# Norm factor from untransposed rows by ScalarE's accumulator, and a third gemm strip (K of head 0) beside V's two, spread between the ada blocks

## The chip, the cores and the metric

One NeuronCore of one Trainium2 chip. The time is the device time of one execution in microseconds (us). The engines of the core work side by side, each with its own list of instructions, and wait for each other by semaphores: TensorE (PE) multiplies, VectorE (DVE) and ScalarE (ACT) work on elements, GpSimd (POOL) does small jobs and starts some transfers, SyncE (SP) starts most transfers. In every listing L12 is line 12 of the kernel.

## The reference, cut to what matters

One inference step of two layers, for a prompt of 256 tokens and 8 sequences of 8 tokens (T = 320 together), in fp32. The change lies in the beginning of layer 0:

```python
def rmsnorm(x, g):
    return x * lax.rsqrt(jnp.mean(x * x, axis=-1, keepdims=True) + EPS) * g

cs = jax.nn.silu(c)                        # one row for each sequence: 9
for i in range(DEPTH):
    mod = cs @ ada_w[i] + ada_b[i]         # ada_w[i]: 2048 x 12288
    sh1, sc1, g1, sh2, sc2, g2 = jnp.split(mod, N_ADA, axis=-1)
    h = rmsnorm(x, norm_mix_g[i]) * (1.0 + sc1[:, None]) + sh1[:, None]
    if i % 2 == 0:
        q, k, v, g = split(h @ ret_w_in[0])   # 8 heads of q 256, k 256, v 512, g 512
        q, k = rope(q, pos), rope(k, pos) * 256 ** -0.5
        ...                                   # retention with states, group norm, gate, w_out
    else:
        ...                                   # pooling mixer
    x = x + g1[:, None] * out
    h = rmsnorm(x, norm_ffn_g[i]) * (1.0 + sc2[:, None]) + sh2[:, None]
    x = x + g2[:, None] * swiglu(h, ffn_w_in[i], ffn_w_out[i])
```

## The kernel before, in words

**Gemm blocks.** A product h @ w is made in *strips* of 256 output columns, a strip in four *gemm blocks* of 512 rows (k = 0..3). A gemm block is 512 KB of weights. SyncE loads it into one of four `raw` slots (`load`, L338), ScalarE rounds it to `w_hi` (`split`, L617), VectorE subtracts to get `w_lo` (L908), and TensorE does the three products w_hi h_hi, w_hi h_lo, w_lo h_hi (24 matmuls of 128 x 320: four chunks of rows, two halves of the columns, three products; L1443). h is held in the same way as `h_hi` and `h_lo`, transposed (features on the partitions).

**Ada blocks.** mod comes from 512 KB blocks of ada_w, each multiplied by silu(c) with eight matmuls into one bank of PSUM. The first 64 of them (`pre_block` b, L1560) give the shift and scale that h needs. They have six slots, e = b % 6, lent from other tiles (in the listings sb_vT, sb_v_s, sb_v_tok, sb_o_s and two pieces of sb_big); SyncE's load of block b waits until block b - 6 is used (`load_pre`, L378). Eight blocks make an ada strip. A finished strip is copied by ScalarE (`copy_pre`, L716), folded by TensorE into a feature-wise form (`fold_pre`, L1564, 8 matmuls) and added to the bias by VectorE (`mod_pre`, L1066). The strips alternate between two PSUM banks (`pre_bank`). Strips 2q and 2q+1 give what is needed to make h for features 4q to 4q+3 of 16 (VectorE and ScalarE `first_group(q)`, ScalarE's rounding L733, VectorE's low part L1084), which counts `h_ready`. Gemm blocks with k = q wait for `h_ready` q+1.

**The norm factor.** x is turned by TensorE in eight steps (`turn_x`), one before each of the ada blocks 4 to 11, and copied to X by VectorE. ScalarE then squares X (`first_square`, L739), VectorE adds four features at a time (`first_sum`, L1090), TensorE adds over the partitions with one-column matmuls (`sum_squares`, L1616), VectorE, GpSimd and TensorE (`spread_rstd`, L1624) make the factor of each token and spread it, and VectorE multiplies (`times_rstd`, L1121).

**The first stage.** What TensorE does between ada blocks stands in a dictionary by hand (`beside`, L1630): the eight gemm blocks of V's two strips of head 0 (`FIRST`, L60), the folds and the norm. The engines' lists of SyncE, ScalarE and VectorE follow the same order, each written out by hand. Behind it come the strips of K and Q (`lap16(ada=True)`), then those of the gate G, then the next heads. Through the first heads, two *ring ada blocks* (L1456, for the later modulations) stand behind each two gemm blocks; they are loaded into the `raw` ring itself, in an order that `ring_places` (L151) gives. A load into a ring slot waits until what lay there is used: a gemm block until VectorE has split it, an ada block until TensorE has read it. SyncE issues the loads in order, so one that waits holds those behind it. `finish_k` (VectorE, L1155 to L1175) rotates K by the cos/sin table once its strip is done. GpSimd loads a piece of the recurrent state (L498) when gemm block 13 is done.

Of the kernel before, what the change touches and what calls it, by code (L numbers as in the profile page):

```python
# [41 lines left out]
H = 8  # L42
# [17 lines left out]
FIRST = [(j, k) for k in range(4) for j in range(2)]  # L60
# [90 lines left out]
def ring_places():  # L151

    head, none = [True] * 4 + [False] * 2, [False] * 2
    halves = none + [True] * 4 + (head + none) * (HEAD_GROUPS - 1) + none * 4 * (H - HEAD_GROUPS) + none
    halves += none * 2 * (1 + 3 * FF_STEPS)
    place, owed = 0, 0
    gemms, adas = [], [None] * PRE_BLOCKS  # L160
    for n, ada in enumerate(halves):
        for k in range(4):
            gemms.append(place)
            place += 1
            if k % 2:
                adas += range(place, place + owed)
                place += owed
                owed = 2 * int(ada)
    return gemms, adas


def decoder_step(nc, a, o):

    with ExitStack() as ctx:
# [3 lines left out]
        def sem(name):  # L178
# [67 lines left out]
                        v_tok[:, :, :].rearrange("p c t -> p (c t)"))])  # L246
        squares = {n: [silu_g[:, 2 * i:2 * i + 2, :] for i in range(2)] for n in (1, 2, 4)}
# [33 lines left out]
        pre_bank = [adab, mbank[0]]  # L281
# [52 lines left out]
        def _(sp):  # L334
# [74 lines left out]
            load_k16(w_in, [KCOL, QCOL], ada=True)  # L409
# [65 lines left out]
        def _(pool):  # L475
# [11 lines left out]
            pool.dma_start(decay[:, :], a["decay"][0]).then_inc(decay_in, 16)  # L487
# [14 lines left out]
            def add_squares(n, s):  # L502

                pool.wait_ge(n_sq, 8 * n - 4 + s + 1)
                if s > 1:
                    pool.wait_ge(n_part, 6 * n - 2 + s - 1)
# [3 lines left out]
            pool.wait_ge(h_ready, 4)  # L510
            for n in range(4):
# [76 lines left out]
        def _(act):  # L588
# [18 lines left out]
            act.dma_start(table[:, C_COS:], a["table"][:, C_COS:]).then_inc(const_in, 16)  # L607
# [22 lines left out]
            def lap(posts, copy=False, ahead=0):  # L630

                for k in range(8):
# [83 lines left out]
            def copy_pre(n):  # L716
# [4 lines left out]
                A(ada_sb[:, :], pre_bank[n % 2][:, 0:BN], ACT.Copy).then_inc(pre_copied, 1)  # L721
# [13 lines left out]
            def first_square(q):  # L735

                for i in range(2):
                    act.wait_ge(pair_free[i], q + 1)
                A(scratch[:, 4 * q:4 * q + 4, :], X[:, 4 * q:4 * q + 4, :], ACT.Square).then_inc(n_sq, 1)  # L739

            act.wait_ge(x_turned, 8)
            first_square(0)
            copy_pre(0)
            first_square(1), first_square(2), first_square(3)
            copy_pre(1)
            split(), split()
            copy_pre(2)
            first_group(0)
            copy_pre(3)
            split(), split()  # L750
            first_group(1)
            copy_pre(4)
            split(), split()
            copy_pre(5)
            first_group(2)
            copy_pre(6)
            split(), split()
            copy_pre(7)
            first_group(3)
# [62 lines left out]
            lap({2: [lambda: finish_v(0)], 3: [lambda: finish_v(1)]})  # L822
# [66 lines left out]
        def _(dve):  # L889
# [35 lines left out]
            def lap(posts, ahead=0):  # L925

                for k in range(8):
# [14 lines left out]
            def factor_of_tokens(n, banks):  # L942
                dve.wait_ge(n_ss, n + 1)
# [114 lines left out]
            def mod_pre(n):  # L1058
# [42 lines left out]
            for s in range(8):  # L1101
                dve.wait_ge(x_turned, s + 1)
                V.tensor_copy(X[:, 2 * s:2 * s + 2, :], pair[s % 2][:, :, 0:T]).then_inc(pair_free[s % 2], 1)
            settle()
            first_sum(0)
            mod_pre(0)
            first_sum(1), first_sum(2), first_sum(3)
            dve.wait_ge(n_ss, 1)
            for t, rows in enumerate((P, P, NS * TS)):
                last = V.tensor_scalar(var[0:rows, t:t + 1], mbank[2][0:rows, P + t:P + t + 1], 1.0 / D, EPS, ALU.mult, ALU.add)  # L1110
            last.then_inc(n_var, 1)
            mod_pre(1)
# [3 lines left out]
            last.then_inc(n_diag, 1)  # L1116
            dve.wait_ge(n_rb, 1)
            rb = mbank[1][:, 0:T].unsqueeze(1).broadcast_to([P, 4, T])

            def times_rstd(q):  # L1120
                V.tensor_tensor(scratch[:, 4 * q:4 * q + 4, :], X[:, 4 * q:4 * q + 4, :], rb, ALU.mult).then_inc(n_xr, 1)  # L1121

            times_rstd(0)
            first_group(0)
            times_rstd(1), times_rstd(2), times_rstd(3)
            first_low(0)
            mod_pre(2)
            split(), split()
            mod_pre(3)
            first_group(1)  # L1130
            split(), split()
            first_low(1)
# [798 lines left out]
```

## Time and profile before

| | |
|---|---|
| median of 3 runs | 3355.7 us (3355.3, 3355.7, 3360.75) |
| profiled execution, span | 3354.4 us (the record holds no other time of this execution) |
| TensorE busy | 3267.7 us, 97% of the span |
| VectorE, ScalarE, GpSimd busy | 1720.1, 1073.4, 135.4 us |

The span runs from the first to the last instruction that the profiler saw. Busy times are sums over the whole span. The stage that the change touches is the first 200 us of it. A row of a timeline gives the start, the time, the engine, line, operation, out<-in and count, and in brackets how long the engine was idle before it and what released it. A row of the chain gives the start, the time and what stood there; a row of windows the busy time of each engine in the window, the clock that TensorE was granted (1.00 is the full one), the share of DMA time and the GB/s.

### The profile page before, as it was taken

The numbers are of one execution on the slowest core, as the hardware profiler recorded it, in microseconds if no ns is written. First come the engines' busy times: TensorE is split into PE (matmuls) and PEld (weight loads), VectorE is DVE, ScalarE is ACT, GpSimd is POOL, SyncE is SP. The second block draws the span as 40 slices with busy tenths as digits, with TensorE's granted clock in tenths as the row PEclk, the third lists the DMA queues.
The fourth block names the chain that finished last, engine by engine and source line by source line (L and its number), as shares of the span: only waits on it lengthen the run. The fifth ranks groups of instructions, "written<-read, shape, count | busy, mean of one in ns | idle before, by whom it ended". The sixth has DMA issues, their size and how long they took to land.

```text
span 3354.4 us, 54503 instructions
## 1 busy us (share of the span) xinstructions
PE 3267.7 (97%) x23627; PEld 3065.3 (91%) x23627; DVE 1720.1 (51%) x2670; ACT 1073.4 (32%) x1286; POOL 135.4 (4%) x174
## 2 busy tenths in 40 slices
PE   7899999999999989999999999998899999999999
PEld 4788898989899878999999999998799999999998
DVE  4335464545746675444444444446845555555555
ACT  2232322322233323232333323334433333333334
POOL 0000000000000020000000000002200000000001
PEclk7999999999999999999999999998899999999999
DMA  9885867768666567776777776773244444444443
GB/s 331 278 279 192 276 211 261 231 222 279 205 194 214 170 227 271 277 238 233 243 253 248 243 248 230 254 244 109 89 151 151 151 148 149 150 151 151 151 148 111
DMA packets 505009, 701.14 MB, mean 209 GB/s; under 512 B 21150, under 2 KB 427103, under 8 KB 504442
## 3 DMA queue, kind: packets, MB, share of 16 engines
q1 hardware_dynamic: 483136, 619.26, 55.4%
q0 software_dynamic: 20544, 75.02, 7.0%
q8 instruction: 186, 3.05, 0.4%
q10 hardware_dynamic: 1090, 3.39, 0.3%
q14 instruction: 53, 0.43, 0.0%
HBM read 656.11 MB, written 41.48 MB: 208 GB/s over the span
## 4 chain that ended last, share of the span: by engine, by line
PE 92%; DVE 4%; DMA 2%; ACT 1%; issue 0%; POOL 0%; ACTq 0%; SPq 0%; DVEq 0%; POOLq 0%
PE pair L1443 80%; PE adab L1456 4%; PE m L1422 1%; DMA sb_raw<-in_ada_w 1%; PE m L1672 1%; PE m L1708 1%; DVE sb_w_lo L908 1%; DMA sb_o_s<-in_ada_w 1%; DVE sb_big L1254 1%; PE pair L1422 0%; DVE sb_X L1026 0%; PE adab L1560 0%; PE m L1734 0%; PE m L1560 0%; DVE sb_silu_g L1369 0%
## 5 line engine op out<-in xcount | busy, mean ns | idle before, releaser
L908 DVE TENSOR_TENSOR sb_w_lo<-sb_raw,sb_w_hi 128x1024 fp32r<-128x1024 f32 x792 | 966.3, 1223 | 1168.3 <-ACT sb_w_hi L617 1162.0
L617 ACT ACTIVATE sb_w_hi<-sb_raw 128x1024 fp32r<-128x1024 f32 x792 | 838.1, 1060 | 1891.3 <-PE pair L1443 1607.1
L1443 PE MATMUL pair<-sb_h_hi,sb_w_hi 128*128 128x320 f32 x4480 | 1043.1, 314 | 17.9 <-DVE sb_h_lo L1007 7.3
L1443 PE MATMUL pair<-sb_h_lo,sb_w_hi 128*128 128x320 f32 x4480 | 1026.0, 310 | 0.0
L1443 PE MATMUL pair<-sb_h_hi,sb_w_lo 128*128 128x320 f32 x4480 | 1025.2, 310 | 0.0
L1443 PEld LDWEIGHTS pair<-sb_h_hi,sb_w_hi 128*128 128x128 f32 x4480 | 751.8, 189 | 49.5 <-issue 39.0
L1443 PEld LDWEIGHTS pair<-sb_h_lo,sb_w_hi 128*128 128x128 f32 x4480 | 755.0, 189 | 0.0
L1443 PEld LDWEIGHTS pair<-sb_h_hi,sb_w_lo 128*128 128x128 f32 x4480 | 753.5, 189 | 0.0
L1443 PE MATMUL pair<-sb_y_hi,sb_w_hi 128*128 128x320 f32 x1840 | 424.6, 312 | 2.9 <-DVE sb_y_lo L1242 2.9
L1443 PE MATMUL pair<-sb_y_hi,sb_w_lo 128*128 128x320 f32 x1840 | 419.3, 309 | 0.0
L1443 PE MATMUL pair<-sb_y_lo,sb_w_hi 128*128 128x320 f32 x1840 | 419.1, 309 | 0.0
L1443 PEld LDWEIGHTS pair<-sb_y_hi,sb_w_hi 128*128 128x128 f32 x1840 | 306.0, 188 | 15.5 <-issue 7.5
L1443 PEld LDWEIGHTS pair<-sb_y_lo,sb_w_hi 128*128 128x128 f32 x1840 | 307.7, 188 | 0.0
L1443 PEld LDWEIGHTS pair<-sb_y_hi,sb_w_lo 128*128 128x128 f32 x1840 | 307.5, 188 | 0.0
L1026 DVE SCALAR_TENSOR_TENSOR sb_X<-pair,sb_mod,sb_X 128x256 f32<-128x256 f32 x302 | 132.3, 479 | 130.3 <-PE pair L1443 128.2
L1026 DVE SCALAR_TENSOR_TENSOR sb_X<-pair,sb_big,sb_X 128x256 f32<-128x256 f32 x174 | 76.2, 479 | 91.7 <-PE pair L1443 91.5
L508 POOL TENSOR_TENSOR sb_rot<-sb_silu_g 128x640 f32<-128x640 f32 x3 | 5.2, 1723 | 1957.7 <-ACT sb_silu_g L660 1957.7
L1456 PE MATMUL adab<-sb_big,sb_csT 128*32 128x256 f32 x1392 | 83.5, 380 | 0.0
L805 ACT ACTIVATE sb_y_hi<-sb_rot 128x640 fp32r<-128x640 f32 x58 | 42.8, 738 | 123.8 <-DVE sb_rot L1325 90.3
L1038 DVE TENSOR_TENSOR sb_X<-sb_X,sb_sample_tmp 128x128 f32<-128x128 f32 x248 | 74.7, 301 | 8.6
L1242 DVE TENSOR_TENSOR sb_y_lo<-sb_rot,sb_y_hi 128x640 fp32r<-128x640 f32 x58 | 47.9, 825 | 47.9 <-ACT sb_y_hi L805 47.9
L1254 DVE SCALAR_TENSOR_TENSOR sb_big<-sb_big,sb_table,m 128x512 f32<-128x512 f32 x96 | 65.8, 740 | 11.2 <-PE adab L1734 11.2
(272 smaller groups left out, 1507.9 us busy)
## 6 DMA issues: line engine op xcount, KB each, us to landing
sb_raw<-in_ffn_w_in SPq DMA_DIRECT2D x352, 512.0 KB, 3.6
sb_big<-in_ada_w SPq DMA_DIRECT2D x194, 512.0 KB, 4.8
sb_raw<-in_ret_w_in SPq DMA_DIRECT2D x192, 512.0 KB, 5.8
sb_raw<-in_ffn_w_out SPq DMA_DIRECT2D x176, 512.0 KB, 3.5
sb_raw<-in_ada_w SPq DMA_DIRECT2D x96, 512.0 KB, 5.3
sb_big<-in_state_ret POOLq DMA_DIRECT2D x32, 1024.0 KB, 8.3
sb_raw<-in_ret_w_out SPq DMA_DIRECT2D x64, 512.0 KB, 4.3
out_state_ret_sample<-sb_big POOLq DMA_DIRECT2D x32, 1024.0 KB, 5.9
```

Of the source, the lines that this page charges most:

```text
L617: A(w_hi[s][:, :, :], raw[slot][:, :, :], ACT.Copy).then_inc(hi_done, 1)
L805: A(hi[:, 2 * j:2 * j + 2, :], y[:, :, :], ACT.Copy).then_inc(y_rounded, 1)
L908: V.tensor_tensor(w_lo[s][:, :, :], raw[slot][:, :, :], w_hi[s][:, :, :].bitcast(F32), ALU.subtract)\
L1026: V.scalar_tensor_tensor(X[:, 2 * s + c, 0:TP], src[c][:, 0:TP], gate[:, chunk + 2 * s + c, 0:1], X[:, 2 * s + c, 0:TP], ALU.mult, ALU.add)
L1038: V.tensor_tensor(x, x, sample_tmp[:, j, :, :], ALU.add).then_inc(pair_free[j], 1)
L1242: V.tensor_tensor(lo[:, 2 * j:2 * j + 2, :], y[:, :, :], hi[:, 2 * j:2 * j + 2, :].bitcast(F32), ALU.subtract).then_inc(signal, 1)
L1254: last = V.scalar_tensor_tensor(s, s, by, four[j][:, :], ALU.mult, ALU.add)
L1422: return nc.tensor.transpose(out, src, ident[0:rows, 0:rows])
L1443: ins = MM(to[m], w[s][:, k, P * m:P * m + P], x[:, c, :], start=first and k == 0 and n == 0, stop=last and k == BK - 1 and n == 2)
L1456: ins = MM(adab[KPAD * j:KPAD * j + KPAD, 0:BN], csT[:, k, :], block[:, BN * j:BN * j + BN], start=k == 0, stop=k == DC - 1)
L1672: ins = MM(mbank[2][:, :], k_tok[:, t, P * d:P * d + P], v_tok[:, t, :], start=t == 0, stop=t == 1)
L1708: ins = MM(mbank[r][KPAD * j:KPAD * j + KPAD, :], q_s[:, d, 4 * r + j, :], state[:, r, d, j, :], start=False, stop=d == 1, skip_group_chec ...
```

## The change

The norm factor now comes from x as it was loaded, with tokens on the partitions: ScalarE squares the three tiles of rows (128, 128 and 64 tokens by 2048) and its accumulator gives the sum of each row. `spread_rstd` moves from block 28 to the last steps of turning x. FIRST has three strips, V's two and K of head 0, the third into the spare halves of two PSUM banks; their twelve gemm blocks stand behind ada blocks by `gemm_at`, and the last four behind the last fold. SyncE loads three of them behind each of ada blocks 15, 31, 47 and 63. All ada strips share one bank. The Q strip then stands alone, with four ring ada blocks behind Q1 and four behind Q3. The table of cos and sin and the first decay are loaded later, the one by ScalarE, the other by GpSimd. The diff, cut:

```diff
-FIRST = [(j, k) for k in range(4) for j in range(2)]
+FIRST_STRIPS, SPARE = 3, 2
+FIRST = [(j, k) for k in range(4) for j in range(FIRST_STRIPS)]
...
+    strips = [0] * FIRST_STRIPS + [2] + [1] * 2 + (head + none) * (HEAD_GROUPS - 1) + ...
...
+        row_sums = stats[:, 0, 0:3]
+        row_squares = [...]
-        pre_bank = [adab, mbank[0]]
...
             def load_first(g):
-                load_block(block_of(w_in, 512 * k, VCOL + BN * j))
+                load_block(block_of(w_in, 512 * k, (VCOL, VCOL + BN, KCOL)[j]))
             for b in range(PRE_BLOCKS):
                 load_pre(b)
-                if b in (19, 31, 47, 55):
-                    g = 2 * (19, 31, 47, 55).index(b)
-                    load_first(g)
-                    load_first(g + 1)
-            load_k16(w_in, [KCOL, QCOL], ada=True)
+                if b % 16 == 15:
+                    for j in range(FIRST_STRIPS):
+                        load_first(b // 16 * FIRST_STRIPS + j)
+            for k in range(4):
+                load_block(block_of(w_in, 512 * k, QCOL), ada=2)
...
             # GpSimd
-            pool.dma_start(decay[:, :], a["decay"][0]).then_inc(decay_in, 16)
...
             pool.wait_ge(h_ready, 4)
+            pool.dma_start(decay[:, :], a["decay"][0]).then_inc(decay_in, 16)
...
             # ScalarE
-            act.dma_start(table[:, C_COS:], a["table"][:, C_COS:]).then_inc(const_in, 16)
...
-            first_square(0)
-            copy_pre(0)
-            first_square(1), first_square(2), first_square(3)
...
+            def square_rows(t):
+                rows = P if t < 2 else NS * TS
+                A(row_squares[t][0:rows, :], x_rows[0:rows, t, :], ACT.Square,
+                  accum_out=row_sums[0:rows, t:t + 1]).then_inc(n_sq, 1 if t < 2 else 2)
+            act.wait_ge(x_in, 48)
+            square_rows(0), square_rows(1), square_rows(2)
+            for q in range(4):
+                copy_pre(2 * q), copy_pre(2 * q + 1)
+                split()
+                first_group(q)
+                split(), split()
+                if q == 1:
+                    act.dma_start(table[:, C_COS:], a["table"][:, C_COS:]).then_inc(const_in, 16)
...
-            lap({2: [lambda: finish_v(0)], 3: [lambda: finish_v(1)]})
+            lap({1: [lambda: finish_v(0)], 2: [lambda: finish_v(1)]}, blocks=4)
...
             # VectorE
+            for q in range(4):
+                times_rstd(q)
+            for q in range(4):
+                mod_pre(2 * q), mod_pre(2 * q + 1)
+                first_group(q)
+                split()
+                first_low(q)
+                split(), split()
...
-            lap({6: [finish_k]})
+            lap({2: [finish_k]}, blocks=4)
...
             # TensorE
-                if i == 0 and n >= 2:
-                    pe_.wait_ge(pre_copied, n - 1)
+                if i == 0 and n:
+                    pe_.wait_ge(pre_copied, n)
...
             for s in range(8):
                 turn_x(s)
                 pre_block(4 + s)
-            beside = {13: lambda: fold_pre(0), 21: lambda: fold_pre(1), 25: sum_squares, 28: spread_rstd,
-                      29: lambda: fold_pre(2), 35: lambda: (fold_pre(3), first_gemm(0)), 37: lambda: first_gemm(1),
-                      41: lambda: first_gemm(2), 43: lambda: fold_pre(4), 45: lambda: first_gemm(3),
-                      51: lambda: fold_pre(5), 55: lambda: (first_gemm(4), fold_pre(6))}
+                if s == 6:
+                    spread_rstd()
+            fold_at = {8 * n + 8: n for n in range(8)}
+            gemm_at = {19: 0, 23: 1, 27: 2, 35: 3, 39: 4, 43: 5, 51: 6, 55: 7}
             for b in range(12, PRE_BLOCKS):
                 pre_block(b)
-                if b in beside:
-                    beside[b]()
+                if b == 13:
+                    fold_pre(0)
+                elif b in fold_at:
+                    fold_pre(fold_at[b])
+                if b in gemm_at:
+                    first_gemm(gemm_at[b])
             fold_pre(7)
-            first_gemm(5)
+            for n in range(8, 4 * FIRST_STRIPS):
+                first_gemm(n)
             C.n["ada"] = PRE_BLOCKS
-            first_gemm(6)
-            first_gemm(7)
...
-            lap16(ada=True)
+            for k in range(4):
+                gemm(range(4 * k, 4 * k + 4), k == 0, k == 3)
+                if k % 2:
+                    for _ in range(4):
+                        ada_of_ring()
             lap16(ada=True)
```

On TensorE, the place of the first gemm block. Before, it stands behind ada block 35 and fold 3 (adab is the bank of the ada strip, pair that of V's first strip):

```order
L1560 MATMUL adab<-sb_o_s,sb_csT 32x256 [waits pre_in3]
L1560 MATMUL adab<-sb_o_s,sb_csT 32x256 x3
L1560 MATMUL adab<-sb_big,sb_csT 32x256 [waits pre_in4]
L1560 MATMUL adab<-sb_big,sb_csT 32x256 x3
L1560 MATMUL adab<-sb_big,sb_csT 32x256 [waits pre_in5]
L1560 MATMUL adab<-sb_big,sb_csT 32x256 x3
L1572 MATMUL m<-sb_table,sb_ada_sb 128x9 [waits mod_dve,pre_copied]
L1572 MATMUL m<-sb_table,sb_ada_sb 128x9 x3
L1443 MATMUL pair<-sb_h_hi,sb_w_hi 128x320 [waits lo_done,pair_free0,h_ready]
```

Now it stands behind ada block 19, three blocks behind fold 1:

```order
L1550 MATMUL m<-sb_table,sb_ada_sb 128x9 [waits mod_dve,pre_copied]
L1550 MATMUL m<-sb_table,sb_ada_sb 128x9 x3
L1538 MATMUL adab<-sb_big,sb_csT 32x256 [waits pre_in5]
L1538 MATMUL adab<-sb_big,sb_csT 32x256 x3
L1538 MATMUL adab<-sb_vT,sb_csT 32x256 [waits pre_in0]
L1538 MATMUL adab<-sb_vT,sb_csT 32x256 x3
L1538 MATMUL adab<-sb_v_s,sb_csT 32x256 [waits pre_in1]
L1538 MATMUL adab<-sb_v_s,sb_csT 32x256 x3
L1421 MATMUL pair<-sb_h_hi,sb_w_hi 128x320 [waits lo_done,pair_free0,h_ready]
```

The gemm block moved 16 ada blocks forward. It needs the h of strips 0 and 1, which fold 1 completes: before, two more folds lie between that fold and the gemm block, now three ada blocks.

On SyncE, the loads behind the last ada block (sb_o_s, L388; with the numbers of the raw slots). Before, K's four gemm blocks follow (raw0 to raw3), then two ring ada blocks and two gemm blocks of Q in turn:

```order
L388 DMA sb_o_s<-in_ada_w 128x2x512
L345 DMA sb_raw0<-in_ret_w_in 128x4x256
L345 DMA sb_raw1<-in_ret_w_in 128x4x256
L345 DMA sb_raw2<-in_ret_w_in 128x4x256
L345 DMA sb_raw3<-in_ret_w_in 128x4x256
L345 DMA sb_raw0<-in_ada_w 128x1024
L345 DMA sb_raw1<-in_ada_w 128x1024
L345 DMA sb_raw2<-in_ret_w_in 128x4x256
L345 DMA sb_raw3<-in_ret_w_in 128x4x256
L345 DMA sb_raw0<-in_ada_w 128x1024
L345 DMA sb_raw1<-in_ada_w 128x1024
L345 DMA sb_raw2<-in_ret_w_in 128x4x256
```

Now three gemm blocks with k = 3 follow the last ada block (L390), then Q's four, then four ring ada blocks:

```order
L390 DMA sb_o_s<-in_ada_w 128x2x512
L347 DMA sb_raw1<-in_ret_w_in 128x4x256
L347 DMA sb_raw2<-in_ret_w_in 128x4x256
L347 DMA sb_raw3<-in_ret_w_in 128x4x256
L347 DMA sb_raw0<-in_ret_w_in 128x4x256
L347 DMA sb_raw1<-in_ret_w_in 128x4x256
L347 DMA sb_raw2<-in_ret_w_in 128x4x256
L347 DMA sb_raw3<-in_ret_w_in 128x4x256
L347 DMA sb_raw0<-in_ada_w 128x1024
L347 DMA sb_raw1<-in_ada_w 128x1024
L347 DMA sb_raw2<-in_ada_w 128x1024
L347 DMA sb_raw3<-in_ada_w 128x1024
```

Four ring ada blocks now stand in a row, the fourth in the slot (raw3) that held Q3.

On VectorE, the instructions around K's rotation (L1155 before, L1133 now), from the last low part of h on. Before, seven gemm blocks are split (sb_w_lo) between the two:

```order
L1084 TENSOR_TENSOR sb_h_lo<-sb_big,sb_h_hi 128x1280 [waits n_hi]
L908 TENSOR_TENSOR sb_w_lo<-sb_raw,sb_w_hi 128x1024 [waits hi_done,const_in]
L908 TENSOR_TENSOR sb_w_lo<-sb_raw,sb_w_hi 128x1024 [waits hi_done] x6
L1155 SCALAR_TENSOR_TENSOR sb_rot<-pair,sb_table 128x320 [waits gemm_done,lo_done]
L1156 SCALAR_TENSOR_TENSOR sb_rot<-pair,sb_table 128x320
```

Now five stand there, and the rotation reads the spare bank:

```order
L1075 TENSOR_TENSOR sb_h_lo<-sb_big,sb_h_hi 128x1280 [waits n_hi]
L899 TENSOR_TENSOR sb_w_lo<-sb_raw,sb_w_hi 128x1024 [waits hi_done] x2
L899 TENSOR_TENSOR sb_w_lo<-sb_raw,sb_w_hi 128x1024 [waits hi_done,const_in]
L899 TENSOR_TENSOR sb_w_lo<-sb_raw,sb_w_hi 128x1024 [waits hi_done] x2
L1133 SCALAR_TENSOR_TENSOR sb_rot<-m,sb_table 128x320 [waits gemm_done,lo_done]
```

The split of Q3 comes behind the rotation's last instruction in the new kernel.

## Rows read from the trace of the kernel before

**Rows 1.** The page's busy times and the chain's shares by engine.

```profile
PE 3267.7 (97%) x23627; PEld 3065.3 (91%) x23627; DVE 1720.1 (51%) x2670; ACT 1073.4 (32%) x1286; POOL 135.4 (4%) x174
...
PE 92%; DVE 4%; DMA 2%; ACT 1%; issue 0%; POOL 0%; ACTq 0%; SPq 0%; DVEq 0%; POOLq 0%
```

**Rows 2.** Timeline of TensorE in the first 200 us.

```profile
40.06 0.64 PE L1560 MATMUL adab<-sb_big,sb_csT 128*32 128x256 f32 x8
...
57.53 2.79 PE L1616 MATMUL m<-sb_ones,sb_silu_g 128*128 128x1 f32 x24
...
101.01 0.64 PE L1560 MATMUL adab<-sb_vT,sb_csT 128*32 128x256 f32 x8 [0.57 <-DMA sb_vT<-in_ada_w]
...
105.08 0.64 PE L1560 MATMUL adab<-sb_o_s,sb_csT 128*32 128x256 f32 x8 [0.72 <-DMA sb_o_s<-in_ada_w]
...
124.67 0.64 PE L1560 MATMUL m<-sb_o_s,sb_csT 128*32 128x256 f32 x8 [0.73 <-DMA sb_o_s<-in_ada_w]
...
190.87 0.75 PE L1456 MATMUL adab<-sb_raw,sb_csT 128*32 128x256 f32 x8 [2.00 <-DMA sb_raw<-in_ada_w]
```

**Rows 3.** The chain of waits in order of time, the first 200 us.

```profile
55.84 1.75 PE m L1560 x16
...
74.27 1.81 PE m L1572 x8
76.07 6.37 PE pair L1443 x24
82.44 1.00 PE adab L1560 x16
83.44 3.71 PE pair L1443 x24
...
112.29 5.53 PE pair L1443 x24
...
125.81 1.37 PE m L1572 x8
...
132.75 14.34 PE pair L1443 x96
...
172.84 7.24 PE pair L1443 x48
...
181.14 9.69 DMA sb_raw<-in_ada_w
...
191.62 8.64 PE pair L1443 x48
```

**Rows 4.** Windows of the first stage: TensorE's granted clock and the DMA share.

```profile
78.00:86.00 8.00, 8.00 (x52) 7.23 (x52) 3.28 (x3) 2.04 (x3) 0.00 (x0) 0.75 0.43 139
98.00:100.00 2.00, 2.00 (x22) 1.59 (x25) 0.00 (x0) 0.69 (x2) 0.00 (x0) 1.00 1.05 384
```

**Rows 5.** Timeline of VectorE: the sums of squares, K's rotation, the splits.

```profile
40.24 6.90 DVE L1090 TENSOR_REDUCE sb_silu_g<-sb_big 128x320 f32<-128x1280 f32 x3
...
158.79 0.49 DVE L1155 SCALAR_TENSOR_TENSOR sb_rot<-pair,sb_table 128x320 f32<-128x320 f32 x1
...
162.90 2.36 DVE L908 TENSOR_TENSOR sb_w_lo<-sb_raw,sb_w_hi 128x1024 fp32r<-128x1024 f32 x2
```

**Rows 6.** Timeline of ScalarE: silu of c, two roundings that wait for loads.

```profile
8.71 1.91 ACT L609 ACTIVATE sb_big<-sb_big 9x2048 f32<-9x2048 f32 x1
...
162.30 1.07 ACT L617 ACTIVATE sb_w_hi<-sb_raw 128x1024 fp32r<-128x1024 f32 x1 [3.49 <-DMA sb_raw<-in_ret_w_in]
169.04 1.06 ACT L617 ACTIVATE sb_w_hi<-sb_raw 128x1024 fp32r<-128x1024 f32 x1 [5.68 <-DMA sb_raw<-in_ret_w_in]
```

**Rows 7.** Timelines of SyncE's and GpSimd's issues beside K and Q.

```profile
158.79 5.75 SPq L345 DMA_DIRECT2D sb_raw<-in_ret_w_in  x2
...
164.15 0.38 SPq L345 DMA_DIRECT2D sb_raw<-in_ret_w_in  x1
...
160.65 0.84 POOL L498 DMA_DIRECT2D sb_big<-in_state_ret  x1 [99.04 <-PE pair L1443]
```

More of the change, by code:

```diff
@@ L151, in ring_places @@
 def ring_places():
-    head, none = [True] * 4 + [False] * 2, [False] * 2
-    halves = none + [True] * 4 + (head + none) * (HEAD_GROUPS - 1) + none * 4 * (H - HEAD_GROUPS) + none
-    halves += none * 2 * (1 + 3 * FF_STEPS)
+    head, none = [1] * 4 + [0] * 2, [0] * 2
+    strips = [0] * FIRST_STRIPS + [2] + [1] * 2 + (head + none) * (HEAD_GROUPS - 1) + none * 4 * (H - HEAD_GROUPS) + none
+    strips += none * 2 * (1 + 3 * FF_STEPS)
     place, owed = 0, 0
     gemms, adas = [], [None] * PRE_BLOCKS
-    for n, ada in enumerate(halves):
+    for ada in strips:
         for k in range(4):
@@ L167, in ring_places @@
                 place += owed
-                owed = 2 * int(ada)
+                owed = 2 * ada
     return gemms, adas
@@ L628, in copy_group, with lap @@
                 C.n["group"] += 1
-            def lap(posts, copy=False, ahead=0):
-                for k in range(8):
+            def lap(posts, copy=False, ahead=0, blocks=8):
+                for k in range(blocks):
                     if k >= ahead:
@@ L923, in taken, with lap @@
                 dve.wait_ge(mod_dve, C("group", MOD_PRE))
-            def lap(posts, ahead=0):
-                for k in range(8):
+            def lap(posts, ahead=0, blocks=8):
+                for k in range(blocks):
                     if k >= ahead:
@@ L1100, in _, with copy_x, times_rstd @@
             then(V.tensor_copy(ada_bT[:, :], mbank[1][:, P:P + 12 * DC]))
[L1101 removed]
+            def copy_x(s):
                 dve.wait_ge(x_turned, s + 1)
                 V.tensor_copy(X[:, 2 * s:2 * s + 2, :], pair[s % 2][:, :, 0:T]).then_inc(pair_free[s % 2], 1)
[L1104 to L1108, printed above, removed]
+            def times_rstd(q):
+                x = X[:, 4 * q:4 * q + 4, :]
+                V.tensor_tensor(scratch[:, 4 * q:4 * q + 4, :], x, mbank[2][:, 0:T].unsqueeze(1).broadcast_to([P, 4, T]),
+                                ALU.mult).then_inc(n_xr, 1)
+            for s in range(4):
+                copy_x(s)
+            dve.wait_ge(n_sq, 4)
             for t, rows in enumerate((P, P, NS * TS)):
[L1110 removed]
+                last = V.tensor_scalar(var[0:rows, t:t + 1], row_sums[0:rows, t:t + 1], 1.0 / D, EPS, ALU.mult, ALU.add)
             last.then_inc(n_var, 1)
[L1112 removed]
+            copy_x(4)
             dve.wait_ge(n_rstd, 1)
@@ L1116, in _ @@
             last.then_inc(n_diag, 1)
-            dve.wait_ge(n_rb, 1)
[L1118 to L1132, printed above, removed]
-            mod_pre(4)
-            mod_pre(5)
-            first_group(2)
-            split(), split()
-            first_low(2)
-            split(), split()
-            mod_pre(6)
-            mod_pre(7)
-            first_group(3)
-            first_low(3)
+            for s in range(5, 8):
+                copy_x(s)
+            settle()
+            dve.wait_ge(pair_free[0], 4)
+            dve.wait_ge(pair_free[1], 4)
+            dve.wait_ge(n_rb, 1)
+            for q in range(4):
[6 more added lines that the diff above has]
+                split(), split()
             dve.wait_ge(const_in, 16)
             def rotate(j, to, to_s, factor, decayed, back=-LOOK):
+                src = spare if j == 0 and C.n["head"] == 0 else [pair[j][:, m, 0:T] for m in range(2)]
                 caught_up()
@@ L1154, in rotate @@
                         settle()
-                    then(V.scalar_tensor_tensor(rot[:, 0, :], pair[j][:, 0, 0:T], factor, f0, ALU.mult, ALU.mult))
-                    then(V.scalar_tensor_tensor(rot[:, 1, :], pair[j][:, 1, 0:T], factor, f1, ALU.mult, ALU.mult))
+                    then(V.scalar_tensor_tensor(rot[:, 0, :], src[0], factor, f0, ALU.mult, ALU.mult))
+                    then(V.scalar_tensor_tensor(rot[:, 1, :], src[1], factor, f1, ALU.mult, ALU.mult))
                     settle()
@@ L1429, in gemm @@
                 pe_.wait_ge(lo_done, C("gemm", 1))
-                if first and C.n["strip"] >= 2:
+                if first and C.n["strip"] >= 2 and p != SPARE:
                     pe_.wait_ge(pair_free[p], C("strip", 0, 2))
@@ L1436, in products @@
             def products(s, p, ks, chunks, first, last, hi=h_hi, lo=h_lo):
-                to = [pair[p][:, m, 0:T] for m in range(2)] if p is not None else spare
+                to = [pair[p][:, m, 0:T] for m in range(2)] if p != SPARE else spare
                 for k in ks:
@@ L1610, in _ @@
             pe_.wait_ge(x_in, 48)
-            def sum_squares():
-                pe_.wait_ge(n_part, 4)
-                for t, rows in enumerate((P, P, NS * TS)):
-                    for q in range(4):
-                        ins = MM(mbank[2][0:rows, P + t:P + t + 1], silu_g[:, q, P * t:P * t + rows], ones[:, 0:1],
-                                 start=q == 0, stop=q == 3)
-                ins.then_inc(n_ss, 1)
             def spread_rstd():
@@ L1819, in ff_end @@
                     pe_.wait_ge(pair_free[half], C("strip", 0, 2))
-                    for i, p in enumerate((0, None)):
+                    for i, p in enumerate((0, SPARE)):
                         if not half:
```

45 lines of the change are left out of this document (11 added, 34 removed).

## The prediction

> **What bounds the kernel now.** I read the page first: TensorE is busy 3267.7 of 3354.4 us and 92% of the chain that ends last is its own [rows 1]. That average hides the first stage, the only place where the change works. So the second view is the chain of waits over the first 200 us, read for what stands between two pieces of TensorE work, the third TensorE's timeline of the same stretch, and the fourth windows of TensorE's clock and of the DMA engines.
>
> In the first stage the bound is the transfer of the 64 ada blocks. From 101.01 to 105.08 TensorE reads four of them and waits 0.72 us for each; three steps take 4.07 us, so 512 KB take **1.357 us** [rows 2], and the DMA share there is full, 1.05 [rows 4]. A gemm block costs 14.34/4 = **3.585 us** at the full clock (granted clock 1.00, 2.4 GHz) and 6.37 us at half (0.50, 1.2 GHz); two ada blocks cost 1.00 us at the full clock and 1.75 at half [rows 3]. A gemm block between ada blocks is therefore free as long as the six ada slots keep the DMA busy, and is not when TensorE stands longer: while it did the fold and gemm 0 (74.27 to 82.44, 8.17 us) no slot came free, and in the window 78 to 86 the DMA share was 0.43 instead of 1.05: 8 x (1 - 0.43/1.05) = 4.7 us without transfers [rows 3, 4]. So a hold costs its length less some **3.5 us** (up to 4, since the refill after it may go a little faster; I take 3.7).
>
> After the stage TensorE is the bound: from 132.75, where h is whole, to 172.84 stand ten gemm blocks and eight ring ada blocks, 10 x 3.585 + 8 x 0.50 = 39.9 of 40.09 us. At 190.87 a ring ada block comes late: 2.00 us idle, and the two gemm blocks behind it take 8.64 instead of 7.24 [rows 2, 3].
>
> The landmarks of before: ada block 63 is read at 124.67, fold 7 starts at 125.81, gemm 6 (the first with k=3) at 132.75, the first G strip at 172.84 [rows 2, 3].
>
> **The change, part by part.**
>
> *Norm factor.* Gone: four squares, four reductions on VectorE (three of them 6.90 us [rows 5]) and 24 one-column matmuls (2.79 us at half clock [rows 2]). Added: three squares of 2048 columns with an accumulator. No row shows the accumulator; the same engine's pass over 2048 columns took 1.91 us [rows 6], so three cost 5.7 us, and 11.5 if the accumulator doubled them. ScalarE has nothing else to do while TensorE turns x, which ends before block 16, and the first user of the factor is h behind fold 1. None of the work removed was on the way: the loads were. I take 0; what it allows is that gemm 0 comes earlier. If the doubled squares made TensorE wait for the factor's spread behind block 10, up to 5.7 us would be lost; the loads queued meanwhile give most of it back.
>
> *Where the stage's loads start.* Ahead of block 16 now stand three gemm loads, 3 x 1.357 = 4.07 us, while the cos/sin table (428 KB) and the decay (192 KB), 620/512 x 1.357 = 1.6 us, go elsewhere. Block 16, read at 40.06 before [rows 2], comes at about 40.06 + 4.07 - 1.6 = 42.5; I take 42.7, with 1.5 either way.
>
> *From block 16 to block 63.* That is 47 more ada loads and six gemm loads: 53 x 1.357 = 71.9 us. To it come three holds, one at each of gemms 0, 3 and 6. Each strip pair is folded behind block 16, 32 or 48, the gemm stands three blocks later, and h takes 6.94 us from the fold to the gemm (125.81 to 132.75 [rows 3]). The fold starts 0.5 us after the read of block 16, h is ready 7.44 after that read, block 19 is done 3 x 1.357 + 0.5 = 4.57 after it: **2.9 us of wait**, then the gemm, whose clock will have fallen: 6.37 us in the first, 5.53 in the others, as at 112.29 [rows 3]. The holds are 9.3, 8.4 and 8.4; less 3.7 each, 5.6 + 4.7 + 4.7 = 15.0 us without transfers. Block 63 is read at 42.7 + 71.9 + 15.0 = 129.6: **+4.9 us** against 124.67. Bounds: +0.9, when the holds cost no more than those of before (one load more, 1.36, less the decay's 0.5); +8, when block 16 is 1.5 late and the refill another 1.5.
>
> *Behind the stage.* Gemm 8 hides in the time from fold 7 to h as gemm 5 did. Seven gemm blocks and the eight ring ada blocks then stand before the G strip where there were ten: 3 x 3.585 = **-10.8 us**. The split of gemm 9 now lies ahead of the last low part on VectorE, in the time in which ScalarE rounds h; its cover gone, it costs its 1.2 us.
>
> *The ring of the Q strip.* Now four ring ada blocks come after Q1 and four after Q3, with two gemm blocks for each four, not four. The fourth of them (A3) goes into Q3's raw slot, so its load waits for Q3's split, which stands on VectorE behind the whole of K's rotation (158.79 to 162.90, 4.1 us [rows 5]). From S, the start of gemm 9: gemm 11 ends at S+10.8, the rotation at S+14.9, the split at S+16.1. From issue to landing such a load took 3.5 us (158.79 to 162.30) and 4.9 beside a state load (164.15 to 169.04), and the state load of 160.65 comes again here [rows 6, 7]; the worst, 9.7, is the step of the chain at 181.14 [rows 3]. TensorE wants A3 at S + 5 x 3.585 + 1.5 = S+19.4; it lands at S+19.6, S+21.0 or S+25.8. The loads of A6 and A7 follow the splits of G0 and G1, whose loads wait for A0 and A1 (S+18.4): G1 lands a load's 1.36 us behind G0, at S+23.3 to S+24.7, is rounded and split 2.3 us later, and A7 is there at S+29.1 to S+31.9, where TensorE wants it at S+28.6 if nothing waited before. So 0.5 to 3.3 us are lost here even if A3 is in time, and A3's delay counts against them. I take the 4.9 row, since the state load lies beside it: 1.6 us of idle at A3, 1.4 for the clock after it (8.64 - 7.24 [rows 3]), A7 about 0.4: **+3.4 us**. Bounds 0.7 and 8.
>
> *Edits at no cost.* One bank for all ada strips makes block 8n wait for ScalarE's copy (TensorE's fold behind it waits for that anyway); 0.5 us each (from the end of block 63 at 125.31 to fold 7 at 125.81 [rows 2, 3]), covered by TensorE's waits for loads; 3.5 for seven without that cover. V's copies and K's rotation one lap earlier in the Q strip have the same lead of one block. The table is asked for behind strip pair 1 and first used in K's rotation, behind pair 3.
>
> **The sum.** +4.9 - 10.8 + 3.4 = -2.5 us. The profiled execution's span is 3354.4, 1.3 under the median of the runs, which is 3355.7; the difference goes on the median: 3355.7 - 2.5 = **3353 us**.
>
> **The rivals.**
>
> *The stage does not grow.* If TensorE keeps its full clock into the three gemms and the refills catch up, block 63 moves by +0.9 only and the ring waits 0.7: 0.9 - 10.8 + 0.7 = -9.2, **3346.5**. For it: gemm 1 at 83.44, between ada blocks, ran at the full clock (3.71 us [rows 3]). Against it: the first of each group follows a wait, and those at 76.07 and 112.29 ran at half.
>
> *TensorE stays at half clock for the stage* (the side of slower). Then 16 ada blocks (14.0), three gemms (19.1), two folds (3.6) and the wait (2.9) make 39.6 us a group, more than the 19 loads' 25.8, and TensorE bounds it. Block 63 is read two groups and one without its last gemm and fold after block 16: 42.7 + 79.2 + 32.3 = 154, +29.5; the sum is +22, **3378**. It decides once a group takes more than the 25.8 + 5 of the loads and their gap; at the full clock it is 16 x 0.5 + 3 x 3.585 + 2 x 1.4 + 2.9 = 24.5, so that is when some two fifths of its work run at half. For it: the stretch around the spread and gemm 0 did run at half. Against: at 98 to 100, with ada and gemm blocks alternating, the granted clock was 1.00 [rows 4]. The Trainium skill ("TensorE: Matmul & The Clock Gate", section "HAM oscillation — how this bites in real kernels") describes this mechanism: a loop of short bursts of matmuls, each behind a wait for a transfer, starts every burst cold. By it the 3378 would be the forecast; the trace agrees with it only at 76.07 and 112.29.
>
> *The ring waits longer.* If A3's load takes the 9.7 us of the chain's step at 181.14, it lands 6.4 us late, and with the clock the ring costs 7.8 instead of 3.4: +4.9 - 10.8 + 7.8 = +1.9, **3358**, still no change.
>
> **How the numbers follow.** Forecast 0.56 (its own range 3349 to 3358, from +2 to +8 for the stage and 0.7 to 5 for the ring), no growth 0.24, half clock 0.08, longer ring 0.12. The range goes from 3345, a little below the no-growth case, to 3361, above the longer ring with the stage at +8; it leaves out the half clock and tails, under 2 in 10. A measurement tells 0.2%, 6.7 us, from no change: under 3349 is faster (0.20 of no growth, 0.08 of the forecast: 0.28), over 3362.4 slower (0.08 and 0.04 of the longer ring: 0.12), the rest, 0.60, the same.
>
> **What the profile after would show.** Block 16 read near 42.7 and block 63 near 129.6; gemm 0 about 50 to 53 behind a wait of some 3 us, at 6.4 us; a window of DMA share well under 1 after each of gemms 0, 3, 6; h whole about 8 us after block 63; the G strip 29.3 us + 3.4 behind that; a wait of 1 to 3 us at the fourth ring ada block after Q1. I am wrong if the squares reach past block 11 and hold TensorE, if the holds are hidden by more than 4 us each, if the granted clock in the stage stays at 0.5, or if the four ring blocks wait much more than 5 us.

## The result, and the profile after

The changed kernel takes 3366.86 us (median of 6 runs) against 3355.2 of the kernel before in the same runs: ratio 1.0034, 95% interval 1.0023 to 1.0046. It is **slower by a third of a per cent**, where 3353 was forecast, in a range of 3345 to 3361. The page of the profile says little of it: TensorE is as busy as before, transfers have 3% of the chain instead of 2%, and the span is 12.5 us longer than that of before.

```profile
span 3366.9 us, 54454 instructions
...
PE 3262.9 (97%) x23603; PEld 3066.4 (91%) x23603; DVE 1710.7 (51%) x2666; ACT 1073.5 (32%) x1288; POOL 135.2 (4%) x174
...
PE 91%; DVE 4%; DMA 3%; ACT 1%; issue 1%; POOL 0%; SPq 0%; ACTq 0%; POOLq 0%; DVEq 0%
```

TensorE's timeline after shows the landmarks of the prediction: blocks 16, 32, 48 and 63, the first gemm block of each group with its wait, the fourth ring ada block, and the first G block. They answer to [rows 2].

```profile
43.93 1.08 PE L1538 MATMUL adab<-sb_big,sb_csT 128*32 128x256 f32 x8 [4.20 <-DMA sb_big<-in_ada_w]
...
52.45 0.53 PE L1421 MATMUL pair<-sb_h_hi,sb_w_hi 128*128 128x320 f32 x2 [2.91 <-DVE sb_h_lo L1075]
...
77.37 1.08 PE L1538 MATMUL adab<-sb_v_tok,sb_csT 128*32 128x256 f32 x8 [4.96 <-DMA sb_v_tok<-in_ada_w]
...
85.83 0.90 PE L1421 MATMUL pair<-sb_h_hi,sb_w_hi 128*128 128x320 f32 x2 [2.86 <-DVE sb_h_lo L1075]
...
111.80 1.08 PE L1538 MATMUL adab<-sb_vT,sb_csT 128*32 128x256 f32 x8 [5.74 <-DMA sb_vT<-in_ada_w]
...
120.27 0.90 PE L1421 MATMUL pair<-sb_h_hi,sb_w_hi 128*128 128x320 f32 x2 [2.86 <-DVE sb_h_lo L1075]
...
140.64 1.08 PE L1538 MATMUL adab<-sb_o_s,sb_csT 128*32 128x256 f32 x8 [3.83 <-DMA sb_o_s<-in_ada_w]
...
172.45 0.73 PE L1434 MATMUL adab<-sb_raw,sb_csT 128*32 128x256 f32 x8 [3.44 <-DMA sb_raw<-in_ada_w]
...
183.92 0.56 PE L1421 MATMUL pair<-sb_h_hi,sb_w_hi 128*128 128x320 f32 x2
```

The reader sees two waits in each group of 16 ada blocks: 4 to 6 us for the first block of the group, whose load stands behind three gemm loads, and 2.9 us for h, three blocks later. The chain of waits after, with the gemm blocks that answer to [rows 3]:

```profile
52.45 5.29 PE pair L1421 x24
...
85.83 6.08 PE pair L1421 x24
...
120.27 5.94 PE pair L1421 x24
...
142.23 1.88 PE m L1550 x8
144.11 5.88 PE m L1421 x24
149.98 7.04 PE pair L1421 x48
...
192.34 10.79 DMA sb_raw<-in_ada_w
```

| us | before | forecast | after |
|---|---|---|---|
| block 16 read | 40.06 | 42.7 | 43.93 |
| block 63 read | 124.67 | 129.6 | 140.64 |
| first gemm block with k = 3 | 132.75 | 137.7 (block 63 + 8.08) | 149.98 |
| first G block | 172.84 | 170.4 | 183.92 |

The loss is whole when block 63 is read: +16.0 us. Behind it TensorE regains 4.9 up to G (+11.1), and by the end the span has +12.5.

The windows after, first from block 16 to block 63, then the three stretches around the first gemm blocks, then three others (last columns: granted clock, DMA share, GB/s):

```profile
43.93:140.64 96.71, 72.70 (x616) 53.74 (x616) 19.39 (x33) 19.75 (x28) 0.00 (x0) 0.80 0.84 293
52.00:60.00 8.00, 7.55 (x59) 6.46 (x60) 2.62 (x3) 1.05 (x2) 0.00 (x0) 0.79 0.36 114
86.00:94.00 8.00, 8.00 (x58) 6.88 (x59) 2.05 (x2) 0.30 (x2) 0.00 (x0) 0.69 0.46 155
120.00:128.00 8.00, 7.73 (x56) 6.62 (x57) 2.48 (x3) 0.58 (x1) 0.00 (x0) 0.68 0.23 81
64.00:72.00 8.00, 7.68 (x84) 5.82 (x88) 0.26 (x2) 0.00 (x0) 0.00 (x0) 1.00 0.95 299
98.00:106.00 8.00, 8.00 (x92) 6.09 (x88) 0.26 (x2) 0.00 (x0) 0.00 (x0) 1.00 0.99 323
134.00:141.00 7.00, 2.63 (x44) 1.08 (x40) 0.00 (x0) 0.00 (x0) 0.00 (x0) 0.84 0.90 283
```

At 1.357 us for 512 KB the stream runs at 386 GB/s. From block 16 to 63 it ran at 293 over 96.71 us, so 96.71 x (1 - 293/386) = 23.3 us of it were lost; the 28.3 MB moved are as many bytes as 54 loads have. In the kernel before, from block 17 to block 63, it ran at 343 over 81.75 us, a loss of 9.1:

```profile
42.92:124.67 81.75, 68.05 (x567) 44.21 (x567) 28.93 (x44) 19.91 (x28) 0.89 (x1) 0.75 0.96 343
```

### The profile page after: what moved, and what is told of

Its sections match the earlier page's. It is cut to its first block, busy times and chain, and to the rows that moved or that the text cites. A ratio compares the mean times of both kernels' runs of the same rounds, so it can differ in the third digit from the quotient of the medians.

```text
span 3366.9 us, 54454 instructions
## 1 busy us (share of the span) xinstructions
PE 3262.9 (97%) x23603; PEld 3066.4 (91%) x23603; DVE 1710.7 (51%) x2666; ACT 1073.5 (32%) x1288; POOL 135.2 (4%) x174
## 4 chain that ended last, share of the span: by engine, by line
PE 91%; DVE 4%; DMA 3%; ACT 1%; issue 1%; POOL 0%; SPq 0%; ACTq 0%; POOLq 0%; DVEq 0%
PE pair L1421 79%; PE adab L1434 4%; DMA sb_raw<-in_ada_w 2%; PE m L1400 1%; PE m L1680 1%; PE m L1644 1%; DVE sb_w_lo L899 1%; PE adab L1538 1%; DVE sb_big L1232 1%; DVE sb_X L1017 0%; PE m L1421 0%; DVE sb_h_lo L996 0%; DVE sb_big L980 0%; PE m L1706 0%; PE m L1550 0%
```

## The experiments

Three theories stood at the start. **H**, the holds: while TensorE waits for h and does the first gemm block of a group, the six ada slots fill and the DMA stands. **L**, the rival: the gemm loads themselves are dear in the stream. **N**: the norm factor's new form costs something. Each ratio is against the kernel before on the same chip; its medians there were 3355.0 to 3356.2 us, so that times of different chips may be set beside each other to about 1 us.

**Fold early** (e1).

```diff
-            fold_at = {8 * n + 8: n for n in range(8)}
+            fold_at = {8 * n + 7: n for n in range(7)}
```

> Each fold now stands directly behind the last block of its strip (7, 15, 23, ...) and no longer behind the first block of the next. Theory H (the ada slots fill while TensorE waits for h and does the first gemm block of a group, and the DMA runs dry): h is made while TensorE waits for the loads anyway, the 2.9 us of wait before gemms 0, 3 and 6 go, ada block 63 is read near 132 instead of 140.6, the run is some 9 us below the changed kernel. Rival L (the gemm loads, in short rows, cost the stream more than 1.36 us each): nothing changes, 140 and 3367.

3356.68 us, ratio 1.0004 (0.9994 to 1.0014): 10 us below the changed kernel, as H has it. Block 63 is read at 132.12, and gemm 3 follows the ada blocks ahead of it without a wait for h. In the changed kernel the fold behind block 32 waited for a block that it doesn't need: TensorE idled 4.96 us for that block, and only then began the 7 us that lead to h.

```profile
132.12 0.64 PE L1538 MATMUL adab<-sb_o_s,sb_csT 128*32 128x256 f32 x8 [0.67 <-DMA sb_o_s<-in_ada_w]
```

**Gemm loads into the holds** (e2).

```diff
-                if b % 16 == 15:
+                if b in (15, 25, 41, 57):
                     for j in range(FIRST_STRIPS):
-                        load_first(b // 16 * FIRST_STRIPS + j)
+                        load_first((15, 25, 41, 57).index(b) * FIRST_STRIPS + j)
```

> The gemm loads of groups 2 to 4 are asked for behind ada blocks 25, 41 and 57 instead of 31, 47 and 63: the last loads that find a free slot before TensorE stands. Theory H: the three loads fill 4.1 us of each dry stretch, so ada block 63 is read near 128 and the run is 10 to 12 us below the changed kernel, about the kernel before. Rival L: as many loads of the same kind before block 63 and three more, so 140 or a little later, and 3367.

3354.72 us, ratio 0.9996 (0.9987 to 1.0005), 12 us below the changed kernel; block 63 at 129.54. TensorE holds about as long (2.14 us of wait and 6.27 us of gemm at 81.69, against 2.86 and 6.08), but the DMA now has work meanwhile: the window around that hold moves 347 GB/s where the changed kernel moved 155.

```profile
129.54 1.08 PE L1538 MATMUL adab<-sb_o_s,sb_csT 128*32 128x256 f32 x8 [2.37 <-DMA sb_o_s<-in_ada_w]
```

```profile
83.00:91.00 8.00, 8.00 (x61) 6.88 (x60) 0.91 (x1) 0.39 (x1) 0.00 (x0) 0.74 1.04 347
```

**No holds** (e3). Eight gemm blocks cut to two matmuls each:

```diff
+                if n < 8:
+                    s = C.n["gemm"] % SPLIT_SLOTS
+                    pe_.wait_ge(lo_done, C("gemm", 1))
+                    ...
+                    for m in range(2):
+                        ins = MM(to[m], w_hi[s][:, 0, P * m:P * m + P], y_hi[:, 0, :], start=k == 0, stop=False)
+                    ins.then_inc(gemm_done, 1)
+                    C.n["gemm"] += 1
+                    return
                 pe_.wait_ge(h_ready, k + 1)
```

> The first eight gemm blocks are cut to two matmuls each with a constant tile in place of h (so V and K are not computed), and don't wait for h; the loads are all the same as in the changed kernel. Theory H: without holds the stream runs through, 53 loads x 1.357 = 72 us from block 16 to block 63, which is read at 116 to 119. Rival L: gemm loads at 2 us or more each and the slow stretches beside them stay, block 63 is read later than 122.

3350.88 us in one run, which leaves out most of eight gemm blocks, so that its time is no measure of the change; the stage is. Block 16 is read at 46.08 and block 63 at 120.20, 1.2 us past what was expected, block 16 having come 2.2 us later than in the changed kernel: 74.1 us for the 53 loads, 1.40 each, where the changed kernel took 96.7 with the same loads. So the holds and what follows them cost 22.6 us, and H stands. L falls as the account of the loss, but a little of it is true: where only gemm loads move (65 to 68) the stream runs at 350 GB/s, and at 386 where only ada loads do (98 to 100), so a gemm load takes 1.50 us and not 1.357. That is 0.9 us for the six.

```profile
120.20 1.08 PE L1538 MATMUL adab<-sb_o_s,sb_csT 128*32 128x256 f32 x8 [0.29 <-DMA sb_o_s<-in_ada_w]
```

```profile
46.00:120.00 74.00, 53.28 (x440) 21.89 (x440) 19.40 (x33) 19.71 (x28) 0.00 (x0) 0.68 1.05 378
65.00:68.00 3.00, 1.72 (x16) 0.36 (x16) 0.00 (x0) 0.49 (x2) 0.00 (x0) 0.80 1.10 350
98.00:100.00 2.00, 0.00 (x0) 0.00 (x0) 0.00 (x0) 0.00 (x0) 0.00 (x0) 0.50 1.05 386
```

The first row is of the timeline, the others of the windows; from 46 to 120 the changed kernel moved 311 GB/s.

**The norm alone** (e4), put into the kernel before: `square_rows` for `first_square`, `first_sum` and `sum_squares`, and

```diff
                 pre_block(4 + s)
+                if s == 6:
+                    spread_rstd()
-            beside = {13: lambda: fold_pre(0), 21: lambda: fold_pre(1), 25: sum_squares, 28: spread_rstd,
+            beside = {13: lambda: fold_pre(0), 21: lambda: fold_pre(1),
```

> The kernel before with the norm factor of the change alone: three squares with the accumulator, spread between the last turns of x; two strips, loads and banks as before. By my reckoning 0: 3355 +- 3, since what goes was beside the loads. If the norm were on the way of the loads it would be 2 us or more faster; if the squares hold TensorE it is slower and block 16 is read later than 41.

3358.08 us, ratio 1.0006 (0.9997 to 1.0016): no difference that this can tell, as reckoned. In the profile the spread, which now lies between two turns, puts block 16 off by 1 us (41.09), but block 17, which waits for its load, is read at 42.95 as before (42.92). Block 63 comes 3.3 us later than before, at 127.94; the medians don't tell that from nothing, and its cause is open. The interval ends at 1.0016, 5.4 us, so N falls as an account of 12 us; a share of it up to that is not excluded.

**Both edits of the stage** (e5): e1 and e2 together.

> Both edits that took the stage down, together: folds directly behind their strips, and the gemm loads of groups 2 to 4 behind ada blocks 25, 41 and 57. Theory H, parts that add: the wait before the first gemm of a group goes and the DMA has three loads more to do while TensorE stands; the stream runs nearly through, block 63 near 121 to 124, and the run is 5 to 8 us below either edit alone (3347 to 3350). If the two cure the same dry stretch (rival S), block 63 stays at 128 to 130 and the run at 3353 to 3355.

3350.9 us, ratio 0.9985 (0.9976 to 0.9994). Block 63 at 125.34: of the 8.5 and 11.1 us that the edits gave alone, 15.3 together, so they overlap by 4.3 and mostly add. This is between H's number and that of S (the rival that both edits cure the same dry stretch), nearer to H, and a little below the kernel before.

```profile
43.00:125.00 82.00, 66.80 (x616) 49.29 (x616) 20.67 (x36) 19.54 (x28) 0.00 (x0) 0.90 1.04 371
```

The stream now runs at 371 GB/s.

**The ring spread** (e6).

```diff
-    strips = [0] * FIRST_STRIPS + [2] + [1] * 2 + ...
+    strips = [0] * 2 + [1] * 4 + ...
...
             for n in range(8, 4 * FIRST_STRIPS):
                 first_gemm(n)
+                if n % 2:
+                    ada_of_ring()
+                    ada_of_ring()
...
                 if k % 2:
-                    for _ in range(4):
+                    for _ in range(2):
                         ada_of_ring()
```

> The changed kernel with its ring ada blocks spread again: two each behind gemms 9 and 11 of the first strips, Q1 and Q3, in place of four behind Q1 and four behind Q3. If the prediction's term for the ring was right, the wait of 3.4 us at the fourth block and the slower clock behind it go: from the start of gemm 9 to the first G block 29.5 us instead of 33.9, and the run is 4 to 5 us below the changed kernel (3362). If the wait only moves to another load, less than 2 us.

3358.88 us, ratio 1.0012 (1.0003 to 1.0021), 8 us below the changed kernel, more than expected; yet up to G the expectation failed: from gemm 9 to G some 32.8 us, not 29.5. The ring ada blocks no longer wait there, but Q0 does, as the chain of waits shows:

```profile
154.44 5.69 DMA sb_raw<-in_ret_w_in
...
161.77 0.50 ACT sb_vT L764
162.26 0.14 issue
162.40 8.81 PE pair L1421 x48
```

Q0 needs the bank that ScalarE's second copy of V frees, and that copy stands behind the rounding of Q2, whose load is late. G begins at 180.45, 3.5 us earlier than in the changed kernel. Of these, 1.9 were there when block 63 was read (138.78), though the edit leaves everything ahead of that as it was: so far apart can two profiles of one stage lie. More came behind G: the next late ring block waits 1.15 us instead of 0.74 + 2.28, and the scores of head 0 begin at 214.68, not 221.73.

**All three** (e7): e5 and e6, with gemm 11's load behind block 63.

> Folds early, gemm loads into the holds (the last of them, of gemm 11, and the ring's behind block 63) and the ring spread. If the three terms add up: block 63 as in the run with the first two, G 4 us earlier behind it, 3343 to 3346, which would be below the kernel before. If the ring's loads only wait elsewhere: as the run with the first two.

3349.12 us, ratio 0.9983 (0.9974 to 0.9992). Not the sum: 1.8 below e5, which the two intervals don't tell apart. The same wait for the copy of V stands ahead of Q0.

```profile
150.91 0.65 PE L1420 MATMUL pair<-sb_h_hi,sb_w_hi 128*128 128x320 f32 x2 [1.77 <-ACT sb_vT L763]
```

**V's copies one lap earlier** (e8): e7 and

```diff
-            lap({1: [lambda: finish_v(0)], 2: [lambda: finish_v(1)]}, blocks=4)
+            lap({0: [lambda: finish_v(0, 1 - LOOK)], 1: [lambda: finish_v(1, 1 - LOOK)]}, blocks=4)
```

> The run with all three edits, and ScalarE's copies of V one lap earlier in the Q strip (behind the splits of Q0 and Q1 instead of Q1 and Q2). In that run Q0 waited 1.77 us for the copy that frees its bank, and the copy stood behind the rounding of Q2, whose load comes late with the spread ring; the two blocks behind the wait took 8.82 instead of 7.23. If that copy's place is what ate the gain of the spread ring: from the start of gemm 9 to the first G block 29.5 to 30 us instead of 32.9, and 3 us below that run (3346). If another load is late in its place: no more than 1 us.

**3343.04 us, ratio 0.9967 (0.9956 to 0.9977)**: faster than both kernels, by 13 and 24 us. From gemm 9 (134.79) to the first G block (164.64) it takes 29.85 us, as expected, where e7 took 32.85, with one ring ada block 0.43 late. The run is 6 us below e7, not the 3 expected; what the rest is isn't shown.

```profile
164.00 0.64 PE L1433 MATMUL adab<-sb_raw,sb_csT 128*32 128x256 f32 x8 [0.43 <-DMA sb_raw<-in_ada_w]
```

```profile
134.79 3.52 PE pair L1420 x24
...
164.64 7.23 PE pair L1420 x48
```

**The first loads earlier** (e9): e8 with `{15: (0, 1, 2)` made `{11: (0, 1, 2)`.

> The run before this one, and the first three gemm loads behind ada block 11 instead of 15, where SyncE's loads are paced by the turning of x and the DMA share is 0.9. If the stream has slack there: block 16 is read up to 1.5 us earlier, and the run is 0 to 1.5 us shorter. If there is none, the ada blocks of that stretch come later by as much, and nothing changes.

3344.44 us, ratio 0.9969 (0.9958 to 0.9979): the same as e8 within what the runs tell. In its profile block 16 is read 1.2 us earlier (45.01 against 46.19), block 63 at 122.50 against 125.85, and G begins 3.1 us earlier (161.53). That fits slack in the stream, but e7 and e8, with one and the same stage, differ by 1.3 us at block 63. The next late ring block waits 2.20 us instead of 1.21, and further ones take the rest. Whether the gain would last with those waits gone was not tried.

## Why the prediction was wrong

The step that failed is "From block 16 to block 63": +4.9 us with a bound of +8, measured +16.0. That holds leave the stream dry was right, as e3 shows; but the step put a price on the hold alone and nothing on what follows it. Piece by piece, from the forecast 129.6 to 140.64:

- *The start of the stage*: block 16 at 43.93, not 42.7: 1.2.
- *The waits for h*: 2.91, 2.86 and 2.86 us, 2.9 forecast. *The first gemm blocks*: 5.29, 6.08 and 5.94 us, 6.37 and 5.53 forecast. *The price of a hold*: the windows of 8 us around them lost 8 x (1 - 114/386) = 5.6, 4.8 and 6.3 us, 16.7 in all; 15.0 forecast: 1.7.
- *A second gap behind each hold*, which the prediction did not have. Behind the hold TensorE reads four blocks in 1.9 us and then does the next gemm block for 3.7, so only four loads are asked for at first, as SyncE's timeline after shows:

```profile
58.37 0.37 SPq L390 DMA_DIRECT2D sb_v_tok<-in_ada_w  x1
58.80 0.45 SPq L390 DMA_DIRECT2D sb_o_s<-in_ada_w  x1
59.29 2.28 SPq L390 DMA_DIRECT2D sb_big<-in_ada_w  x2
63.95 0.37 SPq L390 DMA_DIRECT2D sb_vT<-in_ada_w  x1
```

  Four are asked for by 61.6, the next only at 63.95. The stretches at 64 to 72, 98 to 106 and 134 to 141 ran at 299, 323 and 283 GB/s: 1.8, 1.3 and 1.9 us lost, 5.0. This gap is read from the timeline; no run takes it away by itself. The prediction took the stream to be full again once a hold was over ("the refill after it may go a little faster"). The trace of before has the same gap, just behind the window that I read [rows 4]: gemm 1 and 2 stand two and six blocks behind gemm 0 there, and the four microseconds from 86 on ran at 192 GB/s (the row of its windows):

```profile
86.00:90.00 4.00, 4.00 (x47) 2.88 (x47) 0.00 (x0) 0.38 (x1) 0.00 (x0) 1.00 0.62 192
```

- *More bytes than the 53 loads*: 1.5. By the DMA view 28.38 MB moved in these 96.71 us. Of them SyncE's queue (q1) has 27.84, which are 53.1 loads, as forecast, and ScalarE's (q10) has 0.44, which is the cos/sin table (428 KB):

```profile
q1 hardware_dynamic: 16383, 27.84, 82.9%
q10 hardware_dynamic: 144, 0.44, 1.2%
```

```profile
83.16 0.34 ACTq L750 DMA_DIRECT2D sb_table<-in_table  x1
```

  The prediction took the table away ahead of block 16 and put it nowhere, though it knew that it is asked for behind strip pair 1, inside the stage: 1.1 us of stream. It landed 6.1 us after 83.16, within the second hold (82.97 to 91.91), so that by itself it need not have cost the stage anything; but it makes that hold's 4.8 us smaller than they would be without it.
- The other 1.6 us of the 23.3 lost are spread over the stage. The slower pace of the gemm loads (0.9 us, from e3) is a part of this and of the second gap.

The sum is 11.0. That one order of work costs so much has a cause which the prediction had before it and did not use: it put the fold behind block 16, 32 and 48, as the code does, and reckoned the wait for h from there, without asking what TensorE does before that block. It idles 4 to 6 us for it; e1 moves these folds into that idle time and takes 8.5 us off the stage.

The other terms came out within 1.3 us each. *Behind the stage*, three gemm blocks less and the ring: from gemm 9 to G 33.94 us against 40.09, -6.15, where -10.8 + 3.4 = -7.4 was forecast. *The ring*: the fourth ring ada block was late as reckoned, its load behind Q3's split behind K's rotation; it waited 3.44 us, 1.6 forecast, since the load took 6.4 us and not 4.9, and the clock behind it fell as forecast. A6 and A7 then waited for nothing. *Gemm 8* did not hide wholly: with its fold it ran at the lower clock, 1.88 + 5.88 us, and ended behind h: 149.98 - 140.64 = 9.34 against 8.08 before, 1.3. *The norm*: nothing that the runs tell, as forecast; its squares took 5.8 us and were done before block 6 was read. The later ring stall grew by 1.0 (0.74 + 2.28 us of idle against 2.00). -2.5 + 11.0 + 1.3 + 1.2 + 1.0 = +12.0, against 12.5 of the span.

Of the rivals, *no growth* is what e5 comes near to, with two edits more (block 63 +0.7). *Half clock* did not happen: granted clock 0.80 from block 16 to block 63 (its two levels are 0.50, 1.2 GHz, and 1.00, 2.4 GHz). Behind the waits of 4.96 and 5.74 us for blocks 32 and 48 it was 0.54 (77 to 92) and 0.56 (112 to 127), and the gemm blocks there took 6.08 and 5.94 us; from 64 to 72 and from 98 to 106 it was 1.00. The Trainium skill ("TensorE: Matmul & The Clock Gate", section "HAM oscillation — how this bites in real kernels") has bursts of matmuls behind a wait for a transfer start cold; the trace agrees for these two stretches and not for the stage as a whole. In the trace of before, more ran slow than the two gemm blocks that the prediction names there: the clock was 0.56 from 45.5 to 60 and 0.50 from 62 to 82. *The longer ring* is the side on which the 3.44 us lie, but not the place of the loss. Longer ring and half clock had the slow side, but no rival had it by way of the holds: I priced each hold from one window of before that ended at 86, and bounded the stage by two mishaps of 1.5 us instead of by what a group of loads could lose at most. Two slips of the arithmetic decide nothing: the third group of *half clock*, without a gemm and a fold, is 31.4 and not 32.3, so its time is 3377, and the forecast's own range begins by its terms at 3347.6, not at 3349.

## What to carry to other kernels

Where the bound is a stream of loads with few slots, count how many loads are still asked for when the consumer begins to stand, and not only how long it stands. After such a hold the stream comes back only with the slots that the consumer frees, and a second piece of work placed four blocks on starves it again. Put loads that need no slot of the stream just ahead of such a stretch, and put a dependent chain (here the fold) behind the last thing that it needs, not behind the first of the next group. A spread of loads that removes one wait moves others; read what the instruction behind it then waits for, as with the copy of V, before the edit is called useless.

## What the runs showed of the hardware

A square with the accumulator is two records on ScalarE: the pass, then 0.19 us that read the accumulator, so the sum costs little beside the pass. 64 rows take as long as 128 (1.89 and 1.91 us for 2048 columns). The timeline of ScalarE after, answering to [rows 6]:

```profile
19.64 1.91 ACT L739 ACTIVATE sb_h_lo<-sb_big 128x2048 fp32r<-128x2048 f32 x1 [9.77 <-DMA sb_big<-in_x_sample]
21.45 0.19 ACT L739 ACTIVATION_READ_ACCUMULATOR sb_h_lo<-sb_big 128x1 f32 x1
...
23.44 1.89 ACT L739 ACTIVATE sb_h_hi<-sb_big 64x2048 fp32r<-64x2048 f32 x1
```

The stream of 512 KB loads loses a little pace with shorter rows: in e3 it ran at 386 GB/s while it moved the 2 KB rows of ada_w (98 to 100) and at 350 while it moved the 1 KB rows of the gemm weights (65 to 68), which is 1.50 us a load instead of 1.357. In the trace of before the same two rates stand at 102 to 106 (386) and 110 to 111 (350).
